# Moving work around TensorE's waits in a hybrid attention and Mamba layer: turns, filler pieces, a weight split

### What is the reference?

```python
h = layer_norm(x) * (1 + sc1) + sh1
q, k, v, z, xbc, dt, gates = split(h @ w_in)           # one input projection
attn = block_attention(rope(rms_norm(q)), [cached k ; rope(rms_norm(k))], [cached v ; v])
xs, B, C = split(silu(conv(xbc)))
y = ssd_scan(xs, dt_f, B, C, forward) + ssd_scan(xs, dt_b, B, C, backward) + d_skip * xs
y = rms_norm(y * silu(z))
mix = (sigmoid(g_a) * (attn @ w_attn_o) + sigmoid(g_b) * (y @ w_ssd_o)) @ w_out
x = layer_norm(ALPHA * x + g1 * mix)
h2 = layer_norm(x) * (1 + sc2) + sh2
x = layer_norm(ALPHA * x + g2 * (square(relu(h2 @ w_mlp1 + b1)) @ w_mlp2 + b2))
```

### What was edited?

Four places change, and no arithmetic does. The TensorE transposes of the gate columns and of the cached keys move from between the first two filler pieces to right behind `turn_heads(3)`. `F_LAT` has one piece more in each latent chunk and `F_LAT_G` one less, ahead of group 6. The turn of the last token tile moves from behind `half_unit(2, 0)` to behind `half_unit(3, 0)`. VectorE no longer calls `lower_owed()` after `weights(F_H0)`, so a split that is owed there is done in the next `weights(F_BACK)`.

```diff
-        F_LAT = [2, 2, 2, 2]
-        F_LAT_G = [1, 0, 1, 0, 1, 1, 1, 1]
+        F_LAT = [3, 3, 3, 3]
+        F_LAT_G = [1, 0, 1, 0, 1, 1, 0, 1]
...
             turn_heads(3)

+            pe.wait_ge(s["modc_ok"], 1)
+            pe.wait_ge(tfree["sem"], value(tfree))
+            for n, c in ((0, 2), (1, 5)):
+                last = pe.transpose(tp[0:2 * KT, 0, n * P:(n + 1) * P],
+                                    modc[:, c * KT:(c + 1) * KT].rearrange("p k c -> p (k c)"), ident)
+            last.then_inc(s["gate_turned"], 1)
+            pe.wait_ge(s["kcr_in"], 16)
+            for h in range(HKV):
+                for t in range(NKC):
+                    j = h * NKC + t
+                    last = pe.transpose(tp[:, 2, j * P:(j + 1) * P], kcr[:, t, h * HD:(h + 1) * HD], ident)
+            last.then_inc(turned["sem"], step(turned))
+            step(tfree)
...
-            fill(1)
-            pe.wait_ge(s["modc_ok"], 1)
-            pe.wait_ge(tfree["sem"], value(tfree))
...
-            step(tfree)
-            fill(1)
+            fill(2)
             pe.wait_ge(s["gate_copied"], 2)
             turn_heads(4)
...
                 half_unit(n, 0)
                 if n == 0:
                     turn_tile2(NT - 2)
-                if n == 2:
-                    pe.wait_ge(s["acc_free"], U_OUT + 4 * NT)
-                    turn_tile2(NT - 1)
+            pe.wait_ge(s["acc_free"], U_OUT + 4 * NT)
+            turn_tile2(NT - 1)
             pe.wait_ge(s["h2_ok"], NT)
             for n in range(4):
                 half_unit(n, 1).then_inc(ready["sem"], step(ready))
...
             weights(F_H0)
-            lower_owed()
             step(quad, 4)
```

### What did one profiled run look like?

One profiled execution on the slowest core, in us unless ns is written; L12 is line 12 of the kernel. 1 busy time (PEld: TensorE's weight loads), 2 busy tenths in 40 slices (PEclk: granted clock), 3 DMA queues, 4 the chain that ended last, 5 costly groups with the idle time before them and its releaser, 6 DMA issues.

```text
span 1609.3 us, 27077 instructions
## 1 busy us (share of the span) xinstructions
PE 1547.8 (96%) x11130; PEld 1471.6 (91%) x11130; DVE 970.8 (60%) x1359; ACT 616.4 (38%) x1112; POOL 98.8 (6%) x155
## 2 busy tenths in 40 slices
PE   4999999999999999999999999999999999999997
PEld 2999999999999988988656899999999999999997
DVE  4666566668665698898465453447863343442478
ACT  2443333343563366767465342333421121221120
POOL 1011122100101100000000000000000000000000
PEclk9999999999999999999999999999999999999999
DMA  9555555542868678775700345324122222123221
GB/s 318 165 175 196 169 179 169 178 161 92 283 181 293 227 224 285 229 215 177 275 27 23 130 147 196 125 79 177 53 80 79 79 79 79 54 79 105 79 80 66
DMA packets 159910, 241.62 MB, mean 150 GB/s; under 512 B 8080, under 2 KB 126592, under 8 KB 156736
## 3 DMA queue, kind: packets, MB, share of 16 engines
q1 hardware_dynamic: 136624, 171.45, 32.2%
q0 software_dynamic: 12304, 47.72, 8.2%
q10 hardware_dynamic: 10880, 20.97, 5.0%
HBM read 195.06 MB, written 45.06 MB: 149 GB/s over the span
## 4 chain that ended last, share of the span: by engine, by line
PE 86%; DVE 6%; ACT 4%; SPq 1%; issue 1%; DMA 1%; ACTq 0%; DVEq 0%
PE acc L845 69%; PE tp L845 13%; PE tp L1251 1%; ACT arena L1690 1%; SPq L431 1%; DVE wlo L1961 1%; PE tp L941 1%; DMA arena<-in_w_mod 1%; ACT whi L1468 1%; ACT whi L1827 1%; DVE wlo L2418 1%; PE tp L1298 1%; DVE arena L2236 0%; PE tp L1016 0%; ACT arena L1695 0%
## 5 line engine op out<-in xcount | busy, mean ns | idle before, releaser
L845 PE MATMUL acc<-hh,whi 128*128 128x322 f32 x1152 | 297.9, 319 | 6.2 <-issue 4.2
L845 PE MATMUL acc<-hl,whi 128*128 128x322 f32 x1152 | 291.9, 314 | 0.0
L845 PE MATMUL acc<-hh,wlo 128*128 128x322 f32 x1152 | 290.9, 313 | 0.0
L845 PEld LDWEIGHTS acc<-hh,whi 128*128 128x128 f32 x1152 | 202.3, 192 | 10.6 <-issue 8.2
L1961 DVE TENSOR_TENSOR wlo<-raw,whi 128x2048 fp32r<-128x2048 f32 x74 | 169.4, 2289 | 62.7 <-ACT whi L1468 62.7
L1468 ACT ACTIVATE whi<-raw 128x2048 fp32r<-128x2048 f32 x74 | 141.1, 1907 | 163.7 <-PE acc L845 161.9
L845 PEld LDWEIGHTS acc<-hl,whi 128*128 128x128 f32 x1152 | 203.8, 192 | 0.0
L845 PEld LDWEIGHTS acc<-hh,wlo 128*128 128x128 f32 x1152 | 203.5, 192 | 0.0
L845 PE MATMUL acc<-whi,hh 128*128 128x256 f32 x640 | 183.1, 286 | 0.0
L845 PE MATMUL acc<-whi,hl 128*128 128x256 f32 x640 | 179.9, 281 | 0.0
L845 PE MATMUL acc<-wlo,hh 128*128 128x256 f32 x640 | 179.8, 281 | 0.0
(11 more groups left out here) (278 smaller groups left out, 2677.4 us busy)
## 6 DMA issues: line engine op xcount, KB each, us to landing
raw<-in_w_in SPq DMA_DIRECT2D x38, 1024.0 KB, 8.6
raw<-in_w_mlp SPq DMA_DIRECT2D x32, 1024.0 KB, 5.3
arena<-in_w_mod SPq DMA_DIRECT2D x24, 1024.0 KB, 8.2
arena<-decay_sums_t ACTq DMA_DIRECT2D x40, 512.0 KB, 6.2
arena<-xs_nat SPq DMA_DIRECT2D x8, 1024.0 KB, 10.9
raw<-in_w_ssd_o SPq DMA_DIRECT2D x8, 1024.0 KB, 6.1
y_nat<-arena POOLq DMA_DIRECT2D x6, 1024.0 KB, 6.0
arena<-y_nat SPq DMA_DIRECT2D x6, 1024.0 KB, 6.0
```

What stands on the lines that cost most here:

```text
L845: return pe.matmul(out, l, r, start=first, stop=last)
```

### What were the times without the change?

| what | value |
|---|---|
| time, median of 3 runs (lowest to highest) | 1611.04 us (1609.53 to 1611.72) |
| the profiled execution: time, span | 1611.04 us, 1609.3 us |
| TensorE matmul busy | 1547.8 us, 96% of the span |
| VectorE, ScalarE busy | 970.8 us (60%), 616.4 us (38%) |
| chain that ended last: TensorE, VectorE, ScalarE | 86%, 6%, 4% |
| mean of one `split_lo` (L1961), of one `split_hi` (L1468) | 2289 ns, 1907 ns |
| TensorE's waits for VectorE's L2237 (`weighted`) in the odd pairs of groups, 570 to 960 us | 10.6 us in 5 waits, longest 3.0 us |

### What was predicted before the run?

The prediction took TensorE, 96% busy, to bound the kernel at all four places, so waits opened or closed on it count. It summed 2.4 + 2.2 - 2 + 3.5 = 6.1 us, giving 1617.1 us, range 1611.5 to 1621.

### Faster or slower?

Run time went up by 0.91%.

The changed kernel takes 1624.75 us (median of 4 runs, 1623.07 to 1630.19) beside 1610.44 us for the kernel before on the same chips (1609.53 to 1611.72). The ratio is 1.0091, with a 95% interval of 1.0068 to 1.0112: 14.3 us more, outside the predicted range. All 21 executions of the changed kernel on record lie between 1619.34 and 1630.77 us, with a median of 1623.64 us. The profiled execution, 1621.74 us with a span of 1620.0 us, is one of the shorter ones: 10.7 us above the profiled execution of the kernel before.

What follows compares the result with a forecast made beforehand.

Steps and rivals of the forecast that it cites:

- The moved transposes: After the fourth pair of heads: transposes wait for copies to leave their banks, TensorE standing still about 2.4 us more.
- The split left out: After the context chunk: the 1.06 us wait closes, but the block's first piece starts later, about 2.2 us more net.
- The moved turn of the last tile: From last turn to last low part: only the 0.8 us turn remains as cover, TensorE waits about 3.5 us more.
- The filler pieces: Latent chunks: group 4 waits mostly go, group 3 waits stay, the piece missing at group 6 costs part; 2 us less.
- The rival in the prediction: Latent chunks: group 4 and most group 3 waits vanish, 14 us less, ending near 1605 us; chance of faster 0.08.

### Why was the prediction wrong?

The main cause of the measured 14.3 us is that the change opens waits on an engine that was busy 96% of the time. Three single ones are new: 2.6 us for ScalarE's copies ahead of the moved transposes, 3.1 us for the low part that is put off (where one of 1.1 us closed), and 3.4 us for the last tile. Together they cost 8.4 us, about as forecast. The moved filler pieces opened more waits than they closed and cost 2.2 us, where 2 us less was forecast. On top of this TensorE's clock falls to half behind some of the waits, which the forecast did not have. Of the 8.2 us between the 6.1 us forecast and the 14.3 us measured, 4.2 us are the wrong sign of the pieces, 0.3 us the size of the three waits, and 3.7 us stand beside all waits. With the three single waits alone (the filler pieces as before) the kernel took 11.4 us more than before, and 9.4 us more when TensorE ran products in them that nobody reads.

1. The moved transposes: the prediction was that TensorE stands still for 2.4 us more. Right in mechanism: TensorE waits 2.58 us there, and the stretch is 2.75 us longer where the clock stays up. Alone this part cost 3.4 us.

2. The split left out: the prediction was 2.2 us net, since the low part comes only behind VectorE's add. Right: 3.05 us open, 1.06 us closed, and the stretch is 2.0 us longer where the clock stays up. Alone it cost 4.7 us.

3. The moved turn of the last tile: the prediction was a wait of 3.5 us. Right for the wait, 3.37 us, and the stretch is 3.6 us longer with the wait filled. Alone it cost 5.8 us.

4. The filler pieces: the prediction was 2 us less, from closing the waits at group 4. This step failed, with the wrong sign: with only the pieces moved the kernel took 2.2 us more (interval of the ratio 1.0003 to 1.0023). The waits at group 4 did close, from 4.6 to 1.2 us, and those at groups 2 and 3, which were expected to stay, shrank from 10.6 to 8.5 us, but 8.8 us opened at groups 6 and 7. The two longest of these, 2.5 and 2.4 us, stand at group 6, where the piece that had covered VectorE's lag is gone. That the extra piece ahead of group 0 also delays everything of VectorE and ScalarE that hangs on that group is a reading of the program, not a measurement. The forecast had priced the gain from rows and taken "part" of it back without pricing the loss.

5. What the sum left out: the clock. It put the waits of steps 1 to 3 at 8.1 us, and they came to 2.75 + 2.0 + 3.6 = 8.4 us; with the 2.2 us of the pieces that is 10.6 us. The other 3.7 us of the 14.3 have no wait to stand for them (2.6 us by the median of all 21 executions). What a fall of the clock costs can be read where the work is the same. At the first half unit of the MLP every kernel waits 2.6 us; in seven of eight traces the clock fell behind this wait and the half unit took 5.14 to 5.18 us, and in the eighth, that of the changed kernel, it stayed up and the half unit took 3.65 us. At the new waits a fall cost 1.5 to 1.6 us with the transposes moved alone, with the split left out alone and with the tile turn moved alone. In the changed kernel's own trace the clock stayed up behind the first two waits and fell for longer behind the third (0.85, 0.50 and 0.97 over three stretches of 5 us), which made the way from the turn of that tile to the fifth unit 2.6 us longer than with the wait filled. The Trainium skill, in "TensorE: Matmul & The Clock Gate", section "What's actually happening", says that a gate in front of the array lets pulses through according to how busy TensorE has been recently, at 1.2 or 2.4 GHz. The trace agrees on the two levels, with rows of 0.50 and 1.00.

That the falls make all of the 3.7 us is not shown. The one trace of the changed kernel, 10.7 us longer than that of the kernel before, has 2.6 us more from the fall at the last tile and 1.5 us less from the one missing at the first half unit, so 1.1 us net. With 8.4 us for the three waits, 1.9 us in the latent chunks and the first 20 us of attention, and 0.6 us less ahead of the change, that is about all of its 10.7 us. The median lies 3.0 us above this execution, and no execution longer than this one has a trace; what they lost stays open. Filling the three waits gave 2.0 us back, with intervals that overlap. The spread (1619.34 to 1630.77 us for the changed kernel, 1609.53 to 1611.72 us for the kernel before) fits falls that come in some executions only, but it has another source too: the eight traces differ by up to 3.4 us already at 413 us, ahead of everything that the change touches.

Nor does every fall cost time. In the latent chunks 6.8 us of full clock were lost in the kernel before and 11.9 us in the trace with the three single waits, and the way from the products of the first latent chunk to the first scores of attention took 221.4 and 221.7 us; TensorE's waits there were 3.2 us shorter in turn.

The rival in the prediction, a gain of 14 us in the chunks because ScalarE could run ahead, did not come: its decay matrices for group 2 may not start before group 0 is through TensorE, and the early piece stands ahead of just that group.

### What carries over to other kernels?

On an engine that is busy nearly all the time, work between a producer and a wait is cover: before moving it, take from the timeline how long the chain behind the moved operation is and what will still run in that time. When a filler moves from one place to another, price both ends, the wait that it closes and the wait that it covered where it stood, since the lag that it hid can come up there. And where TensorE sets the pace, allow for more than the length of a wait: the waits of 2.6 to 3.4 us here cost their length, and 1.5 to 2.6 us more in the executions in which the clock fell behind them.

### What was not expected of the hardware?

The same wait can be followed by a fall of the granted clock in one trace and not in another: the 3.05 us for the low part was, with the split left out alone (0.66 over 5 us), and was not in the changed kernel (1.00). The waits need not be long: with only the pieces moved the clock fell at 690 us (0.66 over 5 us), behind waits of 0.66, 0.39 and 0.76 us in the 7 us before. Nor does the fall always come at the same point of a wait. With the tile turn moved alone the clock was 1.00 in the 2 us in which TensorE did nothing and 0.72, 0.50 and 0.93 in the next three stretches of 2 us; in the changed kernel it was 0.87 in the 2 us from 1162 us, in which TensorE did nothing either.
